# Reordering VectorE's work around two attention output projections

### What does this kernel compute?

```
def nsa_mixer(...):
    ...
    o = gates[..., 0:1] * o_cmp + gates[..., 1:2] * o_slc + gates[..., 2:3] * o_win
    o = o.reshape(B, T, ATTN_WIDTH)
    return (o * jax.nn.silu(z)) @ w_out

def dilated_mixer(...):
    ...
    o = jnp.moveaxis(o, 0, 1).reshape(B, T, ATTN_WIDTH)
    return (o * jax.nn.silu(z)) @ w_out
```

### Which lines change?

In both mixers the low part of the first weight unit moves ahead, right behind the gating of the first half; the gating of the second half moves ahead of the rests of the first half's blocks. In `by_halves` 24 matmuls instead of 16 stand ahead of the transposes of the second half: two whole units instead of one and a third. No instruction is added or taken away.

```diff
             def first_half():
                 dve.wait_ge(o_added, 4)
                 gated(0)
+                stream_to("dve", out_units[0])
...
             link(dve.tensor_tensor(o, o, o_part[:, last % 2, :, :, :], ALU.add))
-            turned_left_dve(dve, "nsa_o", range(2))
-            stream_to("dve", out_units[0])
             dve.wait_ge(o_added, last)
             gated(1)
+            turned_left_dve(dve, "nsa_o", range(2))
             stream_to("dve", out_units[2])
             turned_left_dve(dve, "nsa_o", range(2, 4))
...
             steps = gemm_steps(pe, stage, 0, from_lhs, name, 512)
-            for _ in range(16):
+            for _ in range(24):
                 next(steps)
             pe.wait_ge(o_ready, ready + 2)
             turn_tokens(pe, name, src, range(2, 4))
...
                 group_weights()
                 dve.wait_ge(dil_att.pv_read, 2)
                 gated(0)
+                stream_to("dve", out_units[0])
 
             dil_att.dve(dve, link, weigh, lambda i: ada_beside(17, i), shift_tops, first_half)
             dve.wait_ge(dil_att.pv_read, dil_att.groups)
+            gated(1)
             turned_left_dve(dve, "dil_o", range(2))
-            stream_to("dve", out_units[0])
-            gated(1)
             stream_to("dve", out_units[2])
             turned_left_dve(dve, "dil_o", range(2, 4))
```

### What does the profiler show before the change?

How to read it: one execution, slowest core, us unless ns; L and a number is a source line. 1 busy time by engine, 2 the same in 40 slices (tenths; PEclk the granted TensorE clock), 3 DMA queues, 4 the chain that set the end, 5 groups by cost and what they waited for, 6 DMA issues and landing times. The chain is left out here.

```text
span 1302.5 us, 19888 instructions
## 1 busy us (share of the span) xinstructions
PE 1181.5 (91%) x7647; PEld 975.3 (75%) x7647; DVE 863.7 (66%) x1454; ACT 551.3 (42%) x987; POOL 161.0 (12%) x113
## 2 busy tenths in 40 slices
PE   4779799889989889999989999899898898999997
PEld 4665577767767667887878886788887876788786
DVE  4784499579957667965558975895555556555554
ACT  1232266452346453444447763443223336444443
POOL 0001133012132200000100001100404011000011
PEclk9989699798989899999999999898898999999999
DMA  7877155338845446975635553795000043655552
GB/s 259 282 253 242 42 167 190 114 108 286 294 150 165 145 144 224 328 241 178 198 120 187 166 164 110 259 316 184 3 3 3 7 154 118 219 172 172 178 180 79
DMA packets 143480, 221.61 MB, mean 170 GB/s; under 512 B 10823, under 2 KB 66715, under 8 KB 143259
## 3 DMA queue, kind: packets, MB, share of 16 engines
q1 hardware_dynamic: 140512, 216.37, 51.0%
q10 hardware_dynamic: 2875, 3.98, 0.9%
HBM read 219.27 MB, written 1.05 MB: 169 GB/s over the span
## 5 line engine op out<-in xcount | busy, mean ns | idle before, releaser
L534 PE MATMUL bank<-w_parts,lhs_hi 128*128 128x512 f32 (+2 forms) x960 | 394.9, 412 | 15.6 <-ACT w_parts L488 6.9
L488 ACT CAST w_parts<-ring 128x1024 fp32r<-128x1024 f32 (+2 forms) x288 | 289.7, 1034 | 260.7 <-PE bank L536 59.7
L493 DVE TENSOR_TENSOR w_parts<-ring,w_parts 128x1024 fp32r<-128x1024 f32 (+2 forms) x272 | 337.6, 1277 | 81.4 <-ACT w_parts L488 80.5
L536 PE MATMUL bank<-w_parts,lhs_lo 128*128 128x512 f32 (+2 forms) x960 | 387.2, 404 | 0.0
L549 PE MATMUL bank<-w_parts,lhs_hi 128*128 128x512 f32 (+2 forms) x960 | 275.5, 402 | 11.3 <-DVE w_parts L493 11.2
L534 PEld LDWEIGHTS bank<-w_parts,lhs_hi 128*128 128x128 f32 x960 | 188.2, 196 | 57.6 <-issue 14.1
L549 PEld LDWEIGHTS bank<-w_parts,lhs_hi 128*128 128x128 f32 x960 | 182.3, 193 | 54.3 <-DVE w_parts L493 16.6
L536 PEld LDWEIGHTS bank<-w_parts,lhs_lo 128*128 128x128 f32 x960 | 188.1, 196 | 37.1
L664 DVE SCALAR_TENSOR_TENSOR ada_acc<-ring,c_act,ada_acc 128x512 f32<-128x512 f32 x203 | 164.6, 811 | 14.0 <-DMA ring<-in_ada_w 2.9
L611 PE MATMUL bank<-const,arena 128*128 128x128 f32 (+2 forms) x322 | 53.9, 313 | 18.8 <-DVE arena L1283 5.0
L534 PE MATMUL bank<-w_parts,up_hi 128*128 128x512 f32 x176 | 68.9, 392 | 0.0
(11 more groups left out here) (352 smaller groups left out, 1462.4 us busy)
## 6 DMA issues: line engine op xcount, KB each, us to landing
ring<-in_w_ffn_up SPq DMA_DIRECT2D x176, 256.0 KB, 4.1
ring<-in_w_ada SPq DMA_DIRECT2D x72, 512.0 KB, 5.2
ring<-in_ada_w SPq DMA_DIRECT2D x48, 512.0 KB, 4.7
ring<-in_w_ffn_down SPq DMA_DIRECT2D x44, 512.0 KB, 4.6
ring<-in_w_in SPq DMA_DIRECT2D x44, 512.0 KB, 4.6
ring<-in_dil_w_in SPq DMA_DIRECT2D x32, 512.0 KB, 4.6
ring<-in_nsa_w_in SPq DMA_DIRECT2D x20, 512.0 KB, 4.8
ring<-in_w_in SPq DMA_DIRECT2D x20, 416.0 KB, 4.3
```

The source lines that it names most:

```text
L488: eng.copy(hi, raw).then_inc(hi_ready, 1)
L493: eng.tensor_tensor(lo, raw, hi.bitcast(F32), ALU.subtract).then_inc(lo_ready[who], 1)
L534: pe.matmul(b, x_hi, w, start=(k0 + k == 0), stop=False)
L536: mm = pe.matmul(b, x_lo, w, start=False, stop=False)
```

### What were the times without the change?

| | |
|---|---|
| median of 3 runs | 1290.09 us |
| lowest, highest run | 1289.4, 1304.35 us |
| the profiled execution | 1304.35 us, span 1302.5 us |
| TensorE matmul busy | 1181.5 us, 91% of the span |
| VectorE busy | 863.7 us, 66% |
| ScalarE busy | 551.3 us, 42% |
| mean granted TensorE clock | 0.946 |

### Did it help?

The kernel now needs 0.61% more time.

The kernel after the change takes 1301.75 us in the median of 17 runs (1299.1 to 1307.13), the kernel before, timed beside it, 1294.53 us (1287.32 to 1304.35). The ratio is 1.0061, 95% interval 1.0043 to 1.0079: 7.9 us slower (5.6 to 10.2). The two profiled executions stand the other way round (spans of 1302.5 us before, 1298.8 us after): the one of before is the slowest of its runs. So spans of single profiles are not compared here. What is compared is a *stage*: the time from the start of the first half's gating on VectorE to the first matmul on TensorE behind the four units that follow. Each stage is read from the one profiled execution of its kernel, so how much it varies from run to run is not known.

A forecast was written before the change was run, and what follows sets the result against it. TensorE was taken as the bound once it has its left operand. Later starts and new idles, 2 x (1.4 to 3) + 2 x 1 = 5 to 8 us, taken as 6.5, gave 1296.5 us, range 1291 to 1302.

The forecast's parts named there:

- clock terms: Both projections: a clock rising at the same moment leaves about 1.4 us delay each; a new gap lowering it adds a little.
- starting point: Whole kernel: the time before the change, 1290.09 us, the median of three runs, on which the predicted loss was put.
- Neither moved piece was late before: Both projections: low part wanted only after eight matmuls, second gating ended 238.46 us, its transposes began 241.24 us; nothing gained.
- TensorE starts later by about 2.4 to 3 us in each place.: nsa and dil: low part (1.22 us) and second gating (1.22, 1.67 us) ahead of the first rest delay TensorE.
- TensorE idles about 1 us behind the transposes of the second half: nsa and dil: with 24 matmuls ahead, a unit needing the new block follows the transposes directly; about 1 us idle each.
- If the clock rises at the same moment as before, ... half of the delay is left, about 1.4 us each.: Both projections: matmuls ran at granted clock 0.56; those starting later run faster, leaving about 1.4 us of each delay.
- a little if the new gap lowers the clock: Both projections: a small unsized addition to the sum if the new idle behind the second transposes lowers TensorE's clock again.

### Why was the prediction right in the direction and wrong in the clock terms and the starting point?

**The main cause.** TensorE idles 6.5 us more in the two output projections (`nsa` and `dil`). It can start a projection only when VectorE has taken the rest of the first transposed block, that is, the low part of its left operand. The change puts two other pieces of VectorE's work ahead of that rest: the low part of the first weight unit, and the gating of the second half. So the first matmul comes 6.80 us after the start of the first half's gating instead of 4.17 us in nsa, 6.26 instead of 4.12 us in dil. Then TensorE idles a second time, 1.08 us in each, behind the transposes of the second half, because no matmul is left to run while that half's blocks are rounded. The two stages (from the start of the first gating to the end of the projection's four weight units) grow by 4.29 and 2.10 us, 6.4 us beside the measured 7.9 us (5.6 to 10.2). With VectorE's new order alone they grew by 2.65 and 1.34 us, with only the 24 instead of 16 matmuls ahead of the second transposes by 1.05 and 1.02 us; the four add up to 6.1 us. With nothing moved, and VectorE held up so that TensorE started 2.9 and 2.4 us later, the kernel was 9.4 us slower (6.5 to 12.5), 4.2 us of it in the two stages.

**Neither moved piece was late before.** This held: the low part is wanted after eight matmuls, and the second gating had ended 2.8 us before the transposes that read it. Moving them ahead took no idle of TensorE away in the two stages.

**"TensorE starts later by about 2.4 to 3 us in each place."** 2.63 us in nsa; 2.14 us in dil, just under the range. The prediction added up the lengths of the two pieces. It left out that VectorE had been idle ahead of the rest (0.38 us in nsa, 0.82 us in dil), which took up part of them, and that the low part, moved ahead, waits 0.61 us in nsa for its high part.

**TensorE idles about 1 us behind the transposes of the second half.** This held: 1.08 us in both, and the stages grew by 1.05 and 1.02 us when the split was run alone.

**"If the clock rises at the same moment as before, ... half of the delay is left, about 1.4 us each."** This step failed for nsa. There the clock rose 3.3 us later than before (at 242.8 instead of 239.5 us), later by more than the start. The matmuls ran at the lower level for 4.6 us instead of 3.8 us, and the stage lost 4.29 us, more than 2.63 + 1.08: nothing came back. In dil the clock rose 2.8 us after the matmuls began (at 427.2 us) instead of 5.9 us, and of 2.14 + 1.08 us only 2.10 us were left. The terms give 2.4 to 4 us for each place (1.4 to 3, plus 1); nsa lies above that and dil below it. So it is luck that the sum of the stages, 6.4 us, is near the 6.5 us of the prediction.

**The starting point.** This step failed too. The sum was put on 1290.09 us, the median of three runs. Seventeen runs of the same kernel gave 1294.53 us. So 1296.5 us was only 2 us above the kernel before, and 5 us under the measured 1301.75 us. That lies at the very end of the range, 1302 (all 34 recorded runs of the changed kernel have a median of 1302.1 us), although the growth of the medians, 7.2 us, was near the forecast 6.4.

**What the sum left out.** The time doesn't follow the stages alone; "a little if the new gap lowers the clock" was too small a term for what the clock does over the whole span. With only the second gating moved up, the kernel was 4.4 us faster (1.3 to 7.5), though its stages were 1.7 us longer; with only the low part moved up, it was 6.1 us slower, with stages 2.3 us longer. Their mean clocks were 0.961 and 0.952, against 0.956 of before: in the same order as their times. A straight line through 35 runs of the unchanged kernel gives about 1 us for 0.001 of mean clock. The changed kernel had 0.953 in the mean of its 34 runs. As an estimate, 3 to 4 of the 7.9 us go with that lower clock, and about 4 us are left at equal clock; about 3 us are left with the 24 matmuls alone, about 3.5 us with the plain long delay, and next to nothing (0.2 us) with VectorE's order alone, each uncertain by 1 to 1.5 us. So the two costs are shown as idle in the stages; how much of each arrives at the end of the kernel is not settled. Nor is it shown why the granted clock is lower in one kernel than in another, and whether the change lowers it: a plain delay that started TensorE at nearly the same moment as the early gating did was not faster (1.4 us slower, from 1.4 faster to 4.3 slower).

### What carries over to other kernels?

Before moving work ahead on an engine that runs in order, look at what it moves behind: ask which engine waits for the displaced instruction, and whether the moved result was ever waited for. A point where one engine needs a round trip through two others wants independent work left behind it; here eight matmuls (1.9 us) hid a way of about 2 us. And where repeated runs spread by more than the effect looked for, measure the stage in the trace beside the whole time, take the base from many runs, and compare the mean clocks before a difference in time is put down to the change.

### What did the runs show of the hardware?

- The mean granted clock of the unchanged kernel ran from 0.944 to 0.962 over 35 runs on one chip, and its time from 1303.9 to 1285.16 us with it. The Trainium skill (TensorE: Matmul & The Clock Gate, section What's actually happening) says that one kernel can show different numbers of slow matmuls from run to run; the spread of these mean clocks agrees.
- The stretch of small matmuls behind the nsa projection took 7.73 us at the full clock and 10.51 us at a granted 0.68, for the same instructions.
- Moving the attention buffers and the weight parts by 32 bytes in SBUF, with nothing else changed, made the kernel 3.4 us faster (0.6 to 6.1), although its mean clock was lower (0.955 against 0.959), and the matmuls' mean 2 to 4 ns shorter. Which buffer's place does it was not tried.
- An added reading of 1024 constants per partition took VectorE 1.22 us. Put ahead of the rests, with 384 more in dil, it cost nothing measurable with the layout kept (ratio 1.0011, 0.9989 to 1.0033), and the kernel was faster (0.9895) where two columns had also moved the buffers: the place of a buffer can hide what an experiment adds.
